# Tokens in two batches of 32 over four column quarters, with the first batch's queries ahead of the first gather

## The chip, the cores and the metric

One Trainium2 chip, all 8 cores, one launch. Each core runs the same program on its own 64 tokens and no core talks to another. The time is device microseconds of the slowest core; the number to compare is the median of the runs.

## What is computed

A decoder layer over 512 tokens and 16 meta tokens, model width 1024: a recurrent branch and a pooling branch are merged by gates, an output product and a layer norm follow, and then a product-key expert layer (8 heads, top 16 each) and a last layer norm. The part around the change:

```python
mix_out = merged @ w_out
h = layer_norm(ALPHA * h + mix_out, ln1_g, ln1_b)
q = (h @ w_q).reshape(N, 8, 2, 128)
s = einsum("nhpd,hpkd->nhpk", q, sub_keys)      # 128 keys for each half of a head
sv, si = top_k(s, 16); cv, ci = top_k(sum of all pairs of sv, 16)
ids = k1 * 128 + k2; wts = softmax(cv)          # 128 experts for each token
z = gelu(expert_u[ids] . h); ffn = sum(wts * z * expert_v[ids])
h = layer_norm(ALPHA * h + ffn, ln2_g, ln2_b)
```

Everything is float32. An expert's row of u and v together is 2048 numbers, 8 KB.

## The kernel before

**Up to the merged rows** the five engines run hand-written, in-order programs that are tied together by semaphores. Weights come through `ring`, a ring of 16 slots of 512 KB, in the order of `STREAM`; the SP queue issues them (L360), each as soon as the ring slot that it wants was used. The last 16 pieces are `wq`, the query weights. POOL's queue loads `wo`, the norm rows and the keys.

**Output product and norm.** 64 tokens by 1024 columns lie in one PSUM bank as two halves of 64 partitions by 512 columns. `halves` (L431) issues the same 64-column stationary twice, once for each half; the two run side by side in the array. The output product is 8 chunks of two such matmuls (L620). The norm's statistics of both halves are joined by one matmul with `pair` (L640); `xn` is transposed in four squares, and ACT and DVE apply gain and bias while they copy it to `h1t`.

**Queries** come in three pieces (`PIECES`, L645): round 0, round 1, rounds 2 and 3. A round is two heads (one in each half of the partitions), so a core has four rounds of 16 slots, 64 slots in all. For a piece, PE multiplies (L658), ACT copies `q`, PE transposes, ACT copies `qt`, PE makes the scores (L674). Behind the first piece PE also writes `h1` to both halves (L681), which ACT copies to `h1dup`.

**Retrieval and slots.** DVE's `retrieve(rd)` (L1278) finds the 16 experts of a round with top-8 searches; its first index goes out early, then seven, then eight. POOL issues one indirect DMA for each slot (L411): 128 rows of 8 KB, 1.05 MB, into one of 8 buffers `uv`. For slot j, DVE multiplies and sums `h1dup` with u (`hidden`, L1343), ACT takes the gelu (L961), DVE builds a diagonal matrix (`diagonal`, L1350) and PE adds weight times v to the sum in PSUM (L695, `v_used`). Slot j + 8 may be gathered when slot j is used. `retrieve(1)`, `retrieve(2)` and `retrieve(3)` stand in DVE's program ahead of slots 6, 22 and 38. The order on DVE is hidden(j), diagonal(j - 1), so slot 5 is used only behind hidden(6), and that stands behind `retrieve(1)`.

**End.** The last two slots come as separate u and v gathers (L418); then statistics, the last norm and two stores of 128 KB.

Of the kernel before, what the change touches and what calls it, by code (L numbers as in the profile page):

```python
# [28 lines left out]
P = 128  # L29
D = 1024  # L30
# [38 lines left out]
RING = 16  # L69
BUFS = 8  # L70


PIECES = ((0,), (1,), (2, 3))
# [8 lines left out]
WARM = (16, 1, 4, 8)  # L82

SPLIT_SLOTS = 2

# [3 lines left out]
def logits(fill):  # L89
# [11 lines left out]
          + [(f"q{n}", k) for n in range(len(PIECES)) for k in range(len(PIECES[n]) * C // 2)])  # L101
# [27 lines left out]
def layer(nc, xs_d, ln_d, par_d, ident_d, pair_d, sel_d, iota_d, poolw_d, wgr_d, wgl_d, wxp_d, wrnn_d,  # L129
# [19 lines left out]
    pair = place("pair", [P, P], F32)  # L149
# [7 lines left out]
    nmean = place("nmean", [P, 1], F32)  # L157
    ssq = place("ssq", [P, 1], F32)
    sdev = place("sdev", [P, NT], F32)
    rstd = place("rstd", [P, NT], F32)  # L160
    nstat = place("nstat", [P, 2, 10], F32)
    ln1_rows = place("ln1_rows", [P, P], F32)
    ln1_cols = place("ln1_cols", [P, 2, 2, HD // P], F32)
    pick = place("pick", [P, 2, OWN], F32)
    eps = place("eps", [P, 1], F32)

    htown = place("htown", [P, D], F32)
# [5 lines left out]
    yat = place("yat", [P, C, OWN], F32)  # L173
    tha = place("tha", [P, HD], F32)
    thb = place("thb", [P, HD], F32)

    xp = thb
    poolw = place("poolw", [P, POOL_GROUPS, P], F32)
    poolt = place("poolt", [P, POOL_GROUPS, OWN], F32)
    mixt = place("mixt", [P, POOL_GROUPS, OWN], F32)  # L180
# [11 lines left out]
    X = place("X", [P, C, SEQ], F32, r)  # L192
    at_a = r[0]
    A = place("A", [P, 4, SEQ], F32, r)
    at_m = [r[0]]
    M = place("M", [P, 4, SEQ], F32, r)
    squares = place("squares", [P, D], F32, [r[0]])
    at_late = [r[0] + 2 * SEQ * 4]
    RT = place("RT", [P, 4, SEQ], F32, r)
    at_later = [r[0] + 2 * SEQ * 4]  # L200
    IT = place("IT", [P, 4, SEQ], F32, r)
# [12 lines left out]
    assert at_x[0] <= at_a and at_m[0] <= at_a + 8 * SEQ * 4  # L214
# [42 lines left out]
    diag = place("diag", [P, 2, OWN], F32, r)  # L257
    r = [max(r[0], r_after_wo[0])]
    ln_rows = place("ln_rows", [P, 2, 2, HD], F32, r)
    keys = place("keys", [P, 2, D], F32, r)  # L260
    uv = place("uv", [P, BUFS, 2 * D], F32, r)

    with ExitStack() as ctx:
# [10 lines left out]
        pick_ready, cols_done, cols_ready, spread = sem("pick_ready"), sem("cols_done"), sem("cols_ready"), sem("spread")  # L274
        gain_ready, ln_zero = sem("gain_ready"), sem("ln_zero")
# [29 lines left out]
        first_done, out_ready, out_stored = sem("first_done"), sem("out_ready"), sem("out_stored")  # L305
# [5 lines left out]
        XP_BANK, POOLT_BANK, MIXT_BANK, YB_BANK, YA_BANK, O_BANK = 5, 5, 5, 5, 4, 3  # L311
        MGT_BANK, PST_BANK, H1T_BANK = (0, 1), (1, 2), (2, 0)
        Q_BANK, QT_BANK, S_BANK, F_BANK = (3, 0, 2), (4, 1, 3), (5, 6, 4), (7, 1)
        COLS_BANK, LN_BANK, DUP_BANK, WARM_BANK = 7, ((6, 7), (3, 0)), (1, 2), 2
        QUARTERS = HD // 2

        def ln1_column(i, k):
            half, j = k // (HD // P), k % (HD // P)
            return ln1_cols[:, half, i, j:j + 1]
# [19 lines left out]
        def _(sp):  # L339
            def source(name):  # L340
                kind, k = name
                rows = slice(k * P, (k + 1) * P)
                if kind == "rnn":
                    return wrnn_d[k]
                if kind == "xp":
                    return wxp_d[k]
                if kind[0] == "q":
                    return wq_d[k + sum(len(rounds) * C // 2 for rounds in PIECES[:int(kind[1])])]
# [24 lines left out]
            sp.dma_start(poolw[:, :, :], poolw_d).then_inc(pool_in, 16)  # L373
            for constant, source_d in ((pair, pair_d), (sel2, sel_d), (iota, iota_d)):
                sp.dma_start(constant[:, :], source_d).then_inc(const_in, 16)
# [3 lines left out]
            stream(STREAM[POS[("xp", 0)]:])  # L379
            sp.wait_ge(out_ready, 1)  # L380
            for half in range(2):
                sp.dma_start(out_d[:, half * HD:(half + 1) * HD], final[half * OWN:(half + 1) * OWN, :])\
                    .then_inc(out_stored, 16)
            sp.wait_ge(out_stored, 32)

        @block.gpsimd
        def _(pool):
# [7 lines left out]
            G.memset(ln_rows[:, :, :, :], 0.0).then_inc(ln_zero, 1)  # L395
            pool.wait_ge(ln_zero, 1)
            for half in range(2):
                G.dma_start(ln_rows[half * OWN:half * OWN + 1, :, :, :].rearrange("p n k d -> p (n k d)"),
                            ln_d[half:half + 1, :]).then_inc(ln_in, 16)
# [3 lines left out]
            for j in range(SLOTS):  # L403
                if j == 0:
                    pool.wait_ge(idx_ready, 1)
                if j == 1 or j and j % 8 == 0:
                    pool.wait_ge(idx_ready, j // 8 + 2)
                if j >= BUFS:
                    pool.wait_ge(v_used, j - BUFS + 1)
                if j < SLOTS - SPLIT_SLOTS:  # L410
                    G.indirect_dma_start(uv[:, j % BUFS, :], None, uv_d,  # L411
# [3 lines left out]
            for half in range(2):  # L415
                for i in range(SPLIT_SLOTS):
                    slot = (SLOTS - SPLIT_SLOTS + i) % BUFS
                    G.indirect_dma_start(uv[:, slot, half * D:(half + 1) * D], None, rows,  # L418
# [4 lines left out]
        def _(pe):  # L423
# [153 lines left out]
            pe.wait_ge(cols_ready, 1)  # L577
# [12 lines left out]
            for k in range(C):  # L590
                half = k // (C // 2)
                mm(ps[half * OWN:(half + 1) * OWN, O_BANK, (k % 4) * P:(k % 4 + 1) * P],
                   own_rows(k), alpha_ident[:, :], start=k % 4 == 0, stop=False)
# [26 lines left out]
            for k in OUT_ORDER:  # L620
                if k == 2:
                    pe.wait_ge(mgt_dve, 1)
                last = halves(O_BANK, merged_rows(k), wo[:, k, :], False, k == OUT_ORDER[-1])
            last.then_inc(o_done, 1)

            def norm_rows(n, i):

                for half in range(2):
                    at = half * OWN
                    last = mm(ps[at:at + OWN, LN_BANK[n][i], :], pick[:, half, :], ln_rows[:, n, i, :],  # L630
                              start=True, stop=True)
                last.then_inc(spread, 1)

            pe.wait_ge(ln_in, 32)
            pe.wait_ge(pick_ready, 2)
            norm_rows(0, 0)
            keep_warm(WARM[1], S_BANK[0])
            pe.wait_ge(const_in, 48)
            pe.wait_ge(pst_ready, 1)
            mm(ps[:, PST_BANK[0], 0:2], pair[:, :], nstat[:, 0, 0:2], start=True, stop=True).then_inc(pst_done, 1)  # L640
            norm_rows(0, 1)
            keep_warm(WARM[2], S_BANK[0])
            square_transposes(H1T_BANK, xn, h1t_done, ready=xn_ready)
            h1_rows = chunk_of(h1t)
# [815 lines left out]
```

## Time and profile before

| what | value |
|---|---|
| time, median of 3 runs | 371.92 us (371.29 to 372.68) |
| profiled execution, its own time | 372.6 us |
| its span on the slowest core (core 7) | 370.8 us |
| spans of the eight cores | 366.9 to 370.8 us |
| busy share PE, DVE, ACT, POOL | 72%, 66%, 32%, 22% |
| moved by DMA | 111.24 MB, mean 300 GB/s |
| of it the gathers, `wo` and the keys (queue 0) | 72.37 MB |

The busy shares are means over stages with different limits. The slice rows show PE near full for the first 130 us and DMA near full from about 90 us to the end. The rows below are from stretches and single instructions of core 7. The granted clock 1.00 is 2.4 GHz, 0.50 is 1.2 GHz. A float32 matmul shows as two records.

### The profile page before, as it was taken

The page shows a single profiled execution, that of the slowest core. Times are in us where ns is not written, and L with a number is a line of the kernel's source. Part 1 is how long each engine was busy: PE and PEld are TensorE (multiplying, and loading weights), DVE is VectorE, ACT ScalarE, POOL GpSimd, SP SyncE. Part 2 cuts the span into 40 slices and gives each one's busy share as a digit, 9 for nine tenths or more (in the row PEclk, how much of TensorE's full clock was granted, in tenths as well). Part 3 has the DMA queues.
Part 4 walks back from the last instruction along what each step waited for, and adds up shares of the span by engine and source line. Part 5 has one row for each costly group of instructions (what it writes and reads, how often), then busy time and mean ns, then how long its engine had stood idle before and what let it go on. Part 6 is the DMA issues. An engine that isn't in the chain of part 4 may idle for free.

```text
span 370.8 us, 4604 instructions; the slowest of 8 cores (366.9 to 370.8 us)
## 1 busy us (share of the span) xinstructions
PE 265.8 (72%) x1644; PEld 161.2 (43%) x1644; DVE 244.0 (66%) x604; ACT 117.9 (32%) x254; POOL 82.1 (22%) x82
## 2 busy tenths in 40 slices
PE   4779999999999999778508356245465185665972
PEld 4336899895987444424204122022121042222541
DVE  3798989486789935633998434895446974444464
ACT  3748438549779611204211000120001110000001
POOL 0000000000041100250605433215343064443400
PEclk9699999999999999996968755559555585555598
DMA  6999999964989999499999999999999999999991
GB/s 176 309 316 325 320 331 324 279 235 124 308 248 320 332 335 335 147 293 328 332 331 308 310 331 316 342 328 315 330 345 331 338 329 328 331 341 342 332 322 34
DMA packets 22343, 111.24 MB, mean 300 GB/s; under 512 B 2928, under 2 KB 3232, under 8 KB 14256
## 3 DMA queue, kind: packets, MB, share of 16 engines
q0 software_dynamic: 10864, 72.37, 59.1%
q1 hardware_dynamic: 11168, 38.46, 32.7%
q8 instruction: 13, 0.21, 0.2%
q10 hardware_dynamic: 288, 0.11, 0.1%
q14 instruction: 10, 0.08, 0.1%
HBM read 110.67 MB, written 0.26 MB: 299 GB/s over the span
## 4 chain that ended last, share of the span: by engine, by line
PE 39%; DMA 34%; DVE 12%; issue 7%; ACT 4%; SPq 2%; POOL 1%; POOLq 0%; DVEq 0%; ACTq 0%
DMA uv<-uv_d,idx 25%; PE ps L427 6%; PE ps L434 6%; PE ps L695 6%; PE ps L429 6%; PE ps L428 6%; DMA ring<-wgr_d 5%; PE ps L658 4%; DMA uv<-uv_d,last_idx 4%; DVE M L1136 1%; SPq L360 1%; PE ps L630 1%; PE ps L561 1%; PE ps L474 1%; PE ps L674 1%
## 5 line engine op out<-in xcount | busy, mean ns | idle before, releaser
L695 PE MATMUL ps<-uv,diag 128*64 128x256 f32 x512 | 99.8, 537 | 83.1 <-DVE diag L1350 77.5
L1343 DVE CUSTOM_DVE_ANT_0 junk<-h1dup,uv 128x1024 f32<-128x1024 f32 x64 | 78.4, 1226 | 65.1 <-DMA uv<-uv_d,idx 64.0
L695 PEld LDWEIGHTS ps<-uv,diag 128*64 128x64 f32 x512 | 43.0, 184 | 138.5 <-DVE diag L1350 110.6
L411 POOL DMA_INDIRECT uv<-uv_d,idx x62 | 69.9, 1128 | 147.8 <-PE ps L695 109.7
L961 ACT ACTIVATE gz<-z 128x1 f32<-128x1 f32 x64 | 12.9, 203 | 145.6 <-DVE z L1343 135.5
L427 PE MATMUL ps<-ht_hi,whi 128*128 128x256 f32 (+1 forms) x128 | 37.0, 289 | 0.0
L429 PE MATMUL ps<-ht_hi,wlo 128*128 128x256 f32 (+1 forms) x128 | 36.5, 285 | 0.0
L428 PE MATMUL ps<-ht_lo,whi 128*128 128x256 f32 (+1 forms) x128 | 36.3, 284 | 0.0
L392 POOL DMA_DIRECT2D wo<-wo_d x8 | 4.4, 575 | 103.8 <-PE ps L429 103.8
L434 PE MATMUL ps<-ring,ht 128*64 128x512 f32 x96 | 24.6, 640 | 2.6 <-DMA ring<-wgr_d 2.6
L427 PEld LDWEIGHTS ps<-ht_hi,whi 128*128 128x128 f32 x128 | 24.1, 188 | 3.2 <-issue 2.4
L428 PEld LDWEIGHTS ps<-ht_lo,whi 128*128 128x128 f32 x128 | 24.1, 188 | 0.0
L429 PEld LDWEIGHTS ps<-ht_hi,wlo 128*128 128x128 f32 x128 | 24.1, 188 | 0.0
L1350 DVE TENSOR_SCALAR diag<-sel,gz,wts 128x64 f32<-128x64 f32 x64 | 20.0, 313 | 3.6 <-ACT gz L961 3.6
L1100 DVE SCALAR_TENSOR_TENSOR X<-xrp,par,X 128x528 f32<-128x528 f32 x24 | 18.5, 769 | 0.8
L427 PE MATMUL ps<-xc_hi,whi 128*128 128x256 f32 (+1 forms) x64 | 18.5, 289 | 0.5 <-ACT RT L813 0.5
L429 PE MATMUL ps<-xc_hi,wlo 128*128 128x256 f32 (+1 forms) x64 | 18.2, 284 | 0.0
L428 PE MATMUL ps<-xc_lo,whi 128*128 128x256 f32 (+1 forms) x64 | 18.2, 284 | 0.0
L1000 DVE TENSOR_TENSOR wlo<-ring,whi 128x1024 fp32r<-128x1024 f32 x12 | 14.6, 1221 | 0.8 <-ACT whi L743 0.8
L658 PE MATMUL ps<-ring,h1t 128*64 128x256 f32 (+1 forms) x96 | 14.4, 452 | 0.0
L480 PE MATMUL ps<-ident 128*128 128x128 f32 x61 | 11.1, 341 | 3.4 <-DMA ident<-ident_d 3.4
L427 PEld LDWEIGHTS ps<-xc_hi,whi 128*128 128x128 f32 x64 | 12.0, 188 | 1.6 <-issue 0.8
(197 smaller groups left out, 373.0 us busy)
## 6 DMA issues: line engine op xcount, KB each, us to landing
ring<-wgl_d SPq DMA_DIRECT2D x16, 512.0 KB, 18.1
ring<-wq_d SPq DMA_DIRECT2D x16, 512.0 KB, 16.4
ring<-wrnn_d SPq DMA_DIRECT2D x12, 512.0 KB, 13.9
ring<-wgr_d SPq DMA_DIRECT2D x8, 512.0 KB, 16.4
ring<-wpa_d SPq DMA_DIRECT2D x8, 512.0 KB, 8.6
wo<-wo_d POOLq DMA_DIRECT2D x8, 512.0 KB, 10.8
ring<-wxp_d SPq DMA_DIRECT2D x4, 512.0 KB, 13.9
ring<-wpb_d SPq DMA_DIRECT2D x4, 512.0 KB, 5.0
```

What stands on the lines that cost most here:

```text
L411: G.indirect_dma_start(uv[:, j % BUFS, :], None, uv_d, bass.IndirectOffsetOnAxis(ap=idx[:, j:j + 1], axis=0))\
L427: mm(out, lhi, rhi, start=start, stop=False)
L428: mm(out, lhi, rlo, start=False, stop=False)
L429: return mm(out, llo, rhi, start=False, stop=stop)
L434: last = mm(ps[half * OWN:(half + 1) * OWN, bank, :], stationary, tile[:, half * HD:(half + 1) * HD], start=start, stop=stop)
L658: last = mm(ps[half * OWN:(half + 1) * OWN, Q_BANK[n], 0:width], h1_rows(k), ring[:, ring_slot(name), col:col + width], start=k == 0, stop ...
L695: last = mm(ps[half * OWN:(half + 1) * OWN, bank, 0:QUARTERS], diag[:, j % 2, :], uv[:, j % BUFS, at:at + QUARTERS], start=False, stop=j = ...
L961: S_.activation(gz[:, j:j + 1], z[:, j:j + 1], ACT.Gelu_apprx_tanh).then_inc(gz_ready, 1)
L1000: V.tensor_tensor(wlo[:, m % 2, :], ring[:, ring_slot(("rnn", m)), :], whi[:, m % 2, :].bitcast(F32), ALU.subtract).then_inc(rnn_split, 1)
L1100: ins = V.scalar_tensor_tensor(y, x[:, k:k + SEQ], w[k], y, ALU.mult, ALU.add)
L1343: V.tensor_tensor_reduce(junk[:, :], h1dup[:, :], uv[:, j % BUFS, 0:D], 1.0, 0.0, ALU.mult, ALU.add, z[:, j:j + 1]).then_inc(z_ready, 1)
L1350: V.tensor_scalar(diag[:, j % 2, :], sel2[:, :], gz[:, j:j + 1], wts[:, j:j + 1], ALU.mult, ALU.mult)\
```

## The change

The 64 tokens become two batches of 32. The 1024 columns become four quarters of 256 (`GC`), each on 32 partitions, so that one bank row-block holds a batch and `grouped` issues one 32-column stationary four times. A round is now four heads of 32 tokens: rounds 0 and 1 (slots 0 to 31) are batch 0, rounds 2 and 3 batch 1. A query product needs 8 pieces of `wq` rather than 4, in `QUERY_ORDER`. Batch 0's output product, norm, first query product and scores come first; batch 1's output product is laid in pieces between them. Batch 1's norm runs ahead of the slots, its query products and duplication stand ahead of slots 4 and 8 in PE's and in ACT's program. The statistics of four quarters are joined by four matmuls with `masks`. Batch 0's last norm and its store run at slots 33 to 35. The ring gets 20 slots, `diag` four buffers, and the last two `uv` buffers lie where `wo` was, so the gather of slot 6 waits for `o_done` 2. `yat`, `tha`, `thb`, `poolw` and `htown` share memory with other tiles, which brings three waits (`ya_ready` 3 on ACT, `mixt_done` on DVE, `tr_done` on SP).

The diff, cut to its core (PSUM banks, memory layout and replaced bodies left out):

```diff
-RING = 16
+RING = 20
-PIECES = ((0,), (1,), (2, 3))
+PIECES = ((0, 1), (2, 3))
+QUERY_ORDER = (0, 2, 4, 6, 1, 3, 5, 7)
-WARM = (16, 1, 4, 8)
+WARM = (16, 8)
...
+                if j == BUFS - LATE_BUFS:
+                    pool.wait_ge(o_done, 2)
...
+            def grouped(bank, stationary, moving, start, stop):
+                for g in range(GROUPS):
+                    last = mm(ps[g * BATCH:(g + 1) * BATCH, bank, 0:GC], stationary, moving[:, g * GC:(g + 1) * GC],
+                              start=start, stop=stop)
+                return last
...
+            def collected(n):
+                pe.wait_ge(pst_ready, n + 1)
+                for g in range(GROUPS):
+                    last = mm(ps[:, PST_BANK[n], 6 * g:6 * g + 6], masks[:, g, :], stats[:, n, 0:6], start=True, stop=True)
+                last.then_inc(pst_done, 1)
...
+            def duplicated(b):
                 for half in range(2):
+                    for g in (2 * half, 2 * half + 1):
+                        last = mm(ps[:, DUP_BANK[b][half], g % 2 * GC:(g % 2 + 1) * GC], masks[:, g, :], h1[:, b, :],
+                                  start=True, stop=True)
+                    last.then_inc(h1dup_done, 1)
...
+            output_product(0, OUT_ORDER).then_inc(o_done, 1)
+            output_product(1, OUT_ORDER[0:1])
+            pe.wait_ge(mask_ready, GROUPS)
+            collected(0)
+            output_product(1, OUT_ORDER[1:4])
+            normal_transposes(0)
+            query_product(0, 0)
+            output_product(1, OUT_ORDER[4:5])
+            query_transposes(0)
+            output_product(1, OUT_ORDER[5:6])
+            scores(0)
+            output_product(1, OUT_ORDER[6:8]).then_inc(o_done, 1)
...
+            norm_rows(0)
+            query_product(0, 1)
+            query_transposes(1)
+            scores(1)
+            pe.wait_ge(gb_ready, 1)
+            norm_rows(1)
+            pe.wait_ge(h1_ready, 1)
+            duplicated(0)
+            residual(0)
+            pe.wait_ge(gb_ready, 2)
+            collected(1)
+            pe.wait_ge(h1dup_ready, 2)
+            normal_transposes(1)
+            for j in range(SLOTS):
+                if j == 4:
+                    query_product(1, 0)
+                    query_transposes(2)
+                    pe.wait_ge(ce_ready, 1)
+                    scores(2)
+                if j == 8:
+                    query_product(1, 1)
+                    query_transposes(3)
+                    scores(3)
+                    pe.wait_ge(h1_ready, 2)
+                    duplicated(1)
+                    residual(1)
+                slot(j)
...
+            deviation_of(0)
+            even_chunks(0)
+            queries(0)
+            rows_kept(0)
+            queries(1)
+            rows_kept(1)
+            duplicates(0)
             weights_exp(0)
+            deviation_of(1)
+            even_chunks(1)
             for j in range(SLOTS):
+                if j == 4:
+                    queries(2)
+                if j == 8:
+                    queries(3)
+                    duplicates(1)
                 if j in RETRIEVE_AT:
                     weights_exp(RETRIEVE_AT[j])
                 act.wait_ge(z_ready, j + 1)
                 S_.activation(gz[:, j:j + 1], z[:, j:j + 1], ACT.Gelu_apprx_tanh).then_inc(gz_ready, 1)
...
+            def whole_stats(n, values):
+                V.bn_stats(stats[:, n, 0:6], values).then_inc(pst_ready, 1)
                 dve.wait_ge(pst_done, n + 1)
+                V.bn_aggr(nstat[:, n, 0:2], ps[:, PST_BANK[n], 0:6 * GROUPS]).then_inc(nvar_ready, 1)
...
             retrieve(0)
+            weighted(0)
             weigh(0)
+            normalised(1)
+            weighted(1)
             dve.wait_ge(h1dup_ready, 2)
             for j in range(SLOTS):
                 if j in RETRIEVE_AT:
                     retrieve(RETRIEVE_AT[j])
                     weigh(RETRIEVE_AT[j])
...
                 hidden(j)
                 if 0 < j < SLOTS - 1:
                     diagonal(j - 1)
```

## Rows read from the trace of the kernel before

**Rows 1.** Stretches: PE, PEld, DVE, ACT, POOL busy us, then clock, DMA share, GB/s
```profile
80.00:84.00 4.00, 4.00 (x36) 4.00 (x35) 3.86 (x5) 3.14 (x7) 0.00 (x0) 1.00 0.28 107
152.00:156.00 4.00, 3.92 (x34) 2.21 (x32) 3.62 (x21) 1.12 (x3) 1.35 (x2) 1.00 0.00 1
156.00:160.00 4.00, 3.13 (x22) 1.47 (x24) 3.77 (x18) 0.73 (x2) 3.19 (x4) 1.00 0.92 332
157.00:362.00 205.00, 119.04 (x612) 53.91 (x614) 124.72 (x351) 26.03 (x80) 72.10 (x64) 0.65 0.99 327
```
**Rows 2.** Instructions in order of time before the first gather (start, length, engine, line)
```profile
134.44 7.09 PE L434 MATMUL ps<-wo,gr 128*64 128x512 f32 x32
141.57 0.70 DVE L1218 BATCH_NORM_STATS2 stats<-ps 128x6 f32<-128x512 f32 x1 [6.70 <-PE ps L434]
142.64 0.35 PE L640 MATMUL ps<-nstat,pair 128*128 128x2 f32 x2
145.53 3.67 PE L658 MATMUL ps<-ring,h1t 128*64 128x256 f32 x32
149.25 0.38 ACT L940 ACTIVATE q<-ps 128x256 f32<-128x256 f32 x1 [2.89 <-PE ps L658]
150.59 0.66 PE L674 MATMUL ps<-keys,qt 128*64 128x128 f32 x8 [0.47 <-ACT qt L942]
151.37 0.50 DVE L1288 MAX8 sv<-ps 128x8 f32<-128x128 f32 x2 [3.35 <-PE ps L674]
```
**Rows 3.** Other prices, instructions in order of time
```profile
61.70 3.71 PE L561 MATMUL ps<-ring,pooled 128*64 128x128 f32 x64
132.36 0.97 PEld L603 LDWEIGHTS ps<-ident,thb 128*128 128x128 f32 x8 [0.81 <-DVE thb L1190]
132.36 1.16 PE L603 MATMUL ps<-ident,thb 128*128 128x128 f32 x8
152.34 1.08 ACT L946 ACTIVATE h1dup<-ps 128x512 f32<-128x512 f32 x2 [1.80 <-PE ps L681]
168.31 1.28 ACT L951 ACT_TABLE_LOAD   x1
```
**Rows 4.** Gathers issued by POOL: the 1st, 9th and 14th
```profile
153.22 1.01 POOL L411 DMA_INDIRECT uv<-uv_d,idx  x1 [30.94 <-DVE idx L1298]
178.70 1.75 POOL L411 DMA_INDIRECT uv<-uv_d,idx  x1 [14.84 <-PE ps L695]
196.49 1.01 POOL L411 DMA_INDIRECT uv<-uv_d,idx  x1 [10.87 <-PE ps L695]
```
**Rows 5.** DVE in order of time: start of `retrieve(1)`, and the first two slots behind it
```profile
182.55 0.49 DVE L1288 MAX8 sv<-ps 128x8 f32<-128x128 f32 x2
192.71 1.23 DVE L1343 CUSTOM_DVE_ANT_0 junk<-h1dup,uv 128x1024 f32<-128x1024 f32 x1
194.09 1.22 DVE L1343 CUSTOM_DVE_ANT_0 junk<-h1dup,uv 128x1024 f32<-128x1024 f32 x1
```
**Rows 6.** PE in order of time: slots, before and behind its idle stretch
```profile
178.20 1.08 PE L695 MATMUL ps<-uv,diag 128*64 128x256 f32 x8 [0.28 <-DVE diag L1350]
194.23 6.62 PE L695 MATMUL ps<-uv,diag 128*64 128x256 f32 x40 [10.45 <-DVE diag L1350]
209.93 1.97 PE L695 MATMUL ps<-uv,diag 128*64 128x256 f32 x8 [2.90 <-DVE diag L1350]
```
**Rows 7.** Stretches, columns as in rows 1: PE idle, and behind the idle
```profile
184.00:188.00 4.00, 0.00 (x0) 0.00 (x0) 3.66 (x21) 0.00 (x0) 1.34 (x2) 0.96 1.01 340
196.00:200.00 4.00, 3.95 (x28) 2.22 (x26) 4.00 (x10) 0.61 (x3) 2.55 (x3) 0.76 0.94 285
```
**Rows 8.** Chain of waits at the end: start, length, what
```profile
349.72 13.02 DMA uv<-uv_d,last_idx
362.87 0.67 PE ps L695 x4
366.74 0.75 DVE final L1381
```

More of the change, by code:

```diff
@@ L589, in _ @@
             pe.wait_ge(ri_evac, 4 * C)
[L590 to L593, printed above, removed]
+            for b in range(2):
+                for k in QUERY_ORDER:
+                    mm(ps[k // 2 * BATCH:(k // 2 + 1) * BATCH, O_BANK[b], k % 2 * P:(k % 2 + 1) * P],
+                       own_rows(k)[:, b * BATCH:(b + 1) * BATCH], alpha_ident[:, :], start=k % 2 == 0, stop=False)
             def merged_out(j):
@@ new lines, in normal_transposes, with query_product @@
+            def normal_transposes(b):
+                for j in range(2):
+                    pe.wait_ge(xn_ready, 2 * b + j + 1)
+                    nc.tensor.transpose(ps[:, H1T_BANK[b][j], 0:P], xn[:, b, j * P:(j + 1) * P], ident[:, :])\
+                        .then_inc(h1t_done, 1)
+            def query_product(b, n):
+                for k in QUERY_ORDER:
+                    if n == 0:
+                        pe.wait_ge(*((h1t_dve, b + 1) if k % 2 else (h1t_act, GROUPS * b + k // 2 + 1)))
+                    if b == 0:
+                        pe.wait_ge(*ring_full((f"q{n}", k)))
+                    last = grouped(Q_BANK[2 * b + n], h1t[:, b, k % 2, k // 2, :], ring[:, ring_slot((f"q{n}", k)), :],
+                                   k == QUERY_ORDER[0], k == QUERY_ORDER[-1])
+                last.then_inc(q_done, 1)
@@ new lines, in query_transposes, with scores @@
+            def query_transposes(rd):
+                pe.wait_ge(q_ready, rd + 1)
+                square_transposes((QT_BANK[rd],), q[:, rd % 2, :], qt_done, 0, 2)
+            def scores(rd):
+                pe.wait_ge(qt_ready, rd + 1)
+                pe.wait_ge(keys_in, 16)
+                for p in range(2):
+                    for g in range(GROUPS):
+                        key, query = (2 * g + p) * KEYS, p * P + g * BATCH
+                        last = mm(ps[g * BATCH:(g + 1) * BATCH, S_BANK[rd], p * KEYS:(p + 1) * KEYS],
+                                  qt[:, rd % 2, query:query + BATCH], keys[:, rd % 2, key:key + KEYS], start=True, stop=True)
+                last.then_inc(s_ready, 1)
@@ L689, in _, with residual, slot @@
+            def residual(b):
+                mm(ps[:, F_BANK[b], 0:GC], alpha_ident[:, :], h1[:, b, :], start=True, stop=False)
+            def slot(j):
                 pe.wait_ge(diag_ready, j + 1)
@@ L691, in _ @@
                     pe.wait_ge(last_v_in[j - SLOTS + SPLIT_SLOTS], 16)
-                for part, bank in enumerate(F_BANK):
-                    for half in range(2):
-                        at = D + half * HD + part * QUARTERS
-                        last = mm(ps[half * OWN:(half + 1) * OWN, bank, 0:QUARTERS], diag[:, j % 2, :],
-                                  uv[:, j % BUFS, at:at + QUARTERS], start=False, stop=j == SLOTS - 1)
-                    if part == 0 and j == SLOTS - 1:
-                        last.then_inc(first_done, 1)
@@ L936, in _ @@
[L936 to L947 removed]
+                S_.activation(nstat[:, n, 2:3], nstat[:, n, 1:2], ACT.Sqrt, bias=eps[:, 0:1]).then_inc(nsd_ready, 1)
@@ new lines, in rows_kept, with duplicates @@
+            def rows_kept(n):
+                act.wait_ge(spread, n + 1)
+                S_.activation(gb[:, n, :, :].rearrange("p i d -> p (i d)"), ps[:, LN_BANK, :], ACT.Copy).then_inc(gb_ready, 1)
+            def duplicates(b):
+                for half in range(2):
+                    act.wait_ge(h1dup_done, 2 * b + half + 1)
+                    S_.activation(h1dup[:, b, half * HD:(half + 1) * HD], ps[:, DUP_BANK[b][half], :], ACT.Copy)\
+                        .then_inc(h1dup_ready, 1)
```

392 lines of the change are left out of this document (179 added, 213 removed).

## Prediction

> **What bounds the kernel now.** I read the page's slices first, then stretches of 4 us, then the order of time around the first gather, then the chain of waits. Two resources take turns. Up to about 150 us the weights and PE's products run together, with a hole in the transfers at 80 to 84 us (share 0.28) that costs nothing, since PE is full there [rows 1]. From the first gather on the DMA engines are the bound: from 157 to 362 us their share is 0.99 at 327 GB/s, while PE is busy 119 and DVE 125 of 205 us [rows 1]. A gather is 128 rows of 8 KB, 1.05 MB, so 3.21 us at that rate. Between the two lies the only hole near the critical path: the last query weights have landed and no index is there yet, so the share is 0.00 in 152 to 156 us [rows 1]. POOL issued the first gather at 153.22 [rows 4], and as the share is 0.92 in the next stretch I put the first data at 156.0, 2.8 us behind the issue. 64 gathers of 3.21 us make 361.4; the last landed at 362.74 (349.72 + 13.02) [rows 8], so 1.3 us are lag and small dips. From there to the end of the span are 8.1 us.
>
> So the kernel ends at the first data, plus 64 transfers, plus the holes in which DMA has nothing to do. There are eight buffers, and that gives the question to ask of the change: when is the first gather issued, and when are slots used again, so that the next can be issued.
>
> **The first gather.** (a) The output product is 16 matmuls of 512 columns, two side by side, 7.09 us [rows 2]. After, it is 32 of 256 columns for batch 0. If four run side by side this is eight steps of 256 columns, as the first query product is now (16 of 256, two abreast, 3.67 us) [rows 2]: saved 3.4. That two run abreast is seen in the rows: 0.23 us each there, and 0.29 for a full-width one of only 128 columns (four in 1.16) [rows 3]. Four abreast no row shows. The instruction rate allows it: 64 matmul records and as many loads went through in 3.71 us [rows 3], 29 ns apiece, and the new product needs 128 in the same time. The bounds are nothing saved (two abreast) and 3.6; I take 3.4, since the tiles are as independent as the two are.
> (b) The statistics: DVE's first operation (0.70 [rows 2]) has half the columns and two small ones fall away, some 0.7 less in all; `collected` has eight full loads, 0.97 for eight [rows 3], where one small matmul took 0.35 [rows 2]; `xn` is half as wide, 0.3 less. The rest of batch 1's piece adds some 0.1. Together 0.2 less (bounds 0.6 less, 0.6 more).
> (c) The query product now makes four heads instead of two for half the tokens: 32 matmuls, again eight steps, 3.7 us, nothing saved.
> (d) A piece of batch 1's output product (0.46) stands beside each of ACT's copies (0.38) [rows 2], and the scores are eight matmuls in 0.66 to 0.9 us: 0.3 more (0 to 0.8).
> (e) The first index no longer waits for a cast: 0.2 less.
> Sum: 3.5 us earlier. POOL at 149.7, first data at 152.5. The query weights don't stand against it: with 20 ring slots up to four pieces more (1.6 us of transfer each) can go into the hole near 80 us. This gives nothing of its own, as the transfers have drained before the first gather in both kernels.
>
> **Up to the first slot.** `retrieve(0)` starts 3.5 earlier, at 147.9 (from 151.37) [rows 2]. A retrieval with its weights takes 192.71 - 182.55 = 10.2 us [rows 5], 9.5 without: 157.4. `weighted(0)` 0.8: 158.2. `duplicated(0)` is four full-width matmuls of 256 columns, twice the 1.16 us of four of 128 [rows 3], 2.1: 160.4. The last copy (half of 1.08), ACT's table load (1.28) [rows 3] and the exponential: 162.5. Weights 0.7: 163.2. Batch 1's norm now stands here on DVE, priced as the first one (141.57 to 145.53 [rows 2], with the odd chunks 4.2): 167.4. `weighted(1)`: hidden(0) at 168.2. A slot costs DVE 1.38 (194.09 - 192.71) [rows 5]; slot 0 is used at 172.0, 6.7 earlier than the 9th gather shows now (178.70) [rows 4]. DMA would run dry at 152.5 + 8 x 3.21 = 178.2. So far a gain.
>
> **The two insertions.** They are the part that the change adds. PE is nearly idle from 160 to 171, and after such a stretch the granted clock is 0.50: PE idle 10.45 us [rows 6], clock 0.96 in 184 to 188 and, once slots came at 194.23, 0.76 on the mean of 196 to 200 [rows 7], which is 0.5 up to 197.9. So the first 3.7 us of dense work run at half speed.
> Slot 3: 168.2 + 4 x 1.38 + 1.4 = 175.1, plus 1.1 at half clock (half of 1.97, four abreast [rows 6]): 176.2. Then `query_product(1, 0)`: 3.7 us at half speed do half of it, 1.85 the rest: 181.7. ACT's two copies with the transposes (149.25 to 150.59 [rows 2]): 183.1. What is queued behind: on ACT slot 4's gelu stands behind `queries(2)`, on DVE diagonal(4) waits for that gelu, and `retrieve(1)` stands behind diagonal(4). So retrieval starts at 183.6 and ends at 193.8, where in the kernel before PE had nothing to do with it. hidden(6), diagonal(5): 195.2, slot 5 used at 196.3, the 14th gather at 196.4. It is 0.1 us from where it is now (196.49) [rows 4], but DMA is 3.5 us ahead and dry at 152.5 + 13 x 3.21 = 194.2. From issue to data I take 2.5 (bounds 1.0 and the 2.8 above): data at 198.9, **a hole of 4.7**.
> Slot 7 at 199.1. `query_product(1, 1)` 5.5: 204.6. Copies and transposes 1.3, scores 0.9: 206.8. `duplicated(1)` 2.1: 208.9. Last copy, gelu, diagonal, slot 8: 1.7, 210.6. The 17th gather at 210.7, data at 213.2. The three in between were through at 198.9 + 9.6 = 208.5: **a second hole of 4.7**. From then on DVE (1.38) outruns the transfers (3.21) as now, and the retrievals at slots 22 and 38 are covered by eight buffers, as now. Batch 0's norm at slots 33 to 35 costs DVE and ACT some 4 us with two table loads; eight buffers are 25 us: nothing.
>
> **The end.** The last norm is over 256 columns (the last operation 0.75 [rows 8] halves, one statistic of 0.4 falls away, `collected` adds 0.7) and the stores go out on two queues: 1.0 less (0 to 1.7).
>
> **Other edits** are costed at nothing: DVE builds the masks while PE multiplies, POOL's memsets have 30 us idle ahead of the first gather [rows 4], the three new waits are on work that stands well ahead of them in its engine's program. Without their cover each costs under 1 us.
>
> **Sum:** 213.2 + 48 x 3.21 = 367.3, lag 1.3, end 7.1: span 375.7, against 370.8, 4.9 more (-3.5 + 4.7 + 4.7 - 1.0). On the profiled execution's 372.6 that is 377.5. The median shown lies 0.7 below it, so 371.9 + 4.9 = **376.8**.
>
> **Rivals.** *The clock is up in the insertions.* The products take 3.67 each and slots 0.65: 4.6 less, 372.2. For it: slots come every 1.38 us just ahead of both. Against: ten thin microseconds ahead of the first, DVE's retrieval ahead of the second, and such a stretch ended at half clock [rows 7]. 0.20.
> *DMA is never dry: faster.* Only the 3.5 and the 1.0 count: 367.4. It decides at the 17th gather, which must be issued by 152.5 + 16 x 3.21 - 2.5 = 201.4, 9.3 us before my time for it. The slack of the kernel before speaks for it, as a backlog of gathers bridges `retrieve(1)`; against it speak two insertions of 7 and 11 us that ACT and PE serve in order. 0.15.
> *Four abreast give less.* If they gain 3.2 over one, where two gain 2, products are 4.6 instead of 3.67: 1.9 before the first gather, 1.0 in each insertion, some 0.3 in the slots: 381.0. If only two run at once, the change doesn't do what it says, and it is over 390. 0.15 for both.
> The Trainium skill speaks here against the change ("TensorE: Matmul & The Clock Gate", measured speedup vs the span model): three column tiles gained 2.38 where three were hoped for. No run here shows it yet.
>
> **How the numbers follow.** My forecast has 0.50, the rivals 0.20, 0.15 and 0.15. By unknown costs alone the forecast reaches from 373 (issue to data 1.0 twice, (b) and (d) at their ends) to 380. The range goes on to 369.0, which takes in the clock rival and half of what lies towards the fast one, and to 382.0 for the packing. Within 0.5% (371.9, plus or minus 1.9) is about what a measurement of this kernel can tell from no change. Faster: 0.15 and a little of the clock rival, 0.17. Same: 0.19. Slower: 0.64.
>
> **What would show it.** Right: first gather near 149.7; DMA share clearly below 1 in a stretch about 195 to 199 and again about 208 to 213; POOL waiting for slot 8's release to near 210; ACT idle on PE's query product while DVE waits for a gelu; clock 0.5 at the start of both products. Wrong: the 17th gather issued before 202; a query product of four abreast over 4.5 us at clock 1.0; the output product over 4.5 us; or waits of the first products for late query weights.

## The result and the profile after

| | before | after |
|---|---|---|
| time, median | 372.33 us (371.29 to 373.35, 10 runs) | 380.84 us (379.74 to 382.71, 9 runs) |
| ratio, 95% interval | | 1.0231 (1.0210 to 1.0252) |
| profiled execution, its own time | 372.6 us | 382.86 us |
| its span, slowest core | 370.8 us (core 7) | 381.1 us (core 6) |
| first gather issued, mean of eight cores | 152.5 us | 148.8 us |
| 17th gather behind the first, median of cores | 45.2 us | 63.2 us |

The change makes the kernel 8.5 us slower; 4.9 was forecast. The spans of the two profiled executions differ by 10.3. All rows below are of core 6, the slowest after. On the chips of e9 to e12 most executions were disturbed on some cores (a lower clock and a longer span there), so for these kernels only undisturbed executions or cores are used.

The kernel after, instructions in order of time up to the first gather (start, length, engine, line), against [rows 2]:

```profile
135.59 4.09 PE L646 MATMUL ps<-wo,gr 128*32 128x256 f32 x72
139.31 0.43 DVE L1295 BATCH_NORM_STATS2 stats<-ps 128x6 f32<-128x256 f32 x1 [2.19 <-PE ps L646]
...
143.08 3.66 PE L646 MATMUL ps<-ring,h1t 128*32 128x256 f32 x64 [0.18 <-ACT h1t L1002]
...
148.87 0.50 DVE L1378 MAX8 sv<-ps 128x8 f32<-128x128 f32 x2 [5.24 <-PE ps L691]
...
150.51 1.01 POOL L433 DMA_INDIRECT uv<-uv_d,idx  x1 [25.97 <-DVE idx L1386]
```

From the output product's start to the statistics it is 3.72 us, where it was 7.13. The query product has 32 matmuls instead of 16 and takes 3.66 instead of 3.67. From the output product's start to the gather it is 14.92 against 18.78, 3.9 less. Core 6 started that product 1.15 later than core 7 did before, so only 2.7 are seen there.

The same, behind the first gather: ACT's late copy, then both insertions, against [rows 4 to 6]:

```profile
157.11 1.05 PE L699 MATMUL ps<-ln_rows,pick 128*32 128x256 f32 x16
...
163.35 0.60 ACT L1013 ACTIVATE gb<-ps 128x512 f32<-128x512 f32 x1 [6.76 <-remote]
...
173.15 1.22 DVE L1433 CUSTOM_DVE_ANT_0 junk<-h1dup,uv 128x1024 f32<-128x1024 f32 x1
...
177.91 1.40 POOL L433 DMA_INDIRECT uv<-uv_d,idx  x1 [16.31 <-PE ps L646]
...
181.01 4.44 PE L646 MATMUL ps<-ring,h1t 128*32 128x256 f32 x64
...
186.96 0.30 DVE L1440 TENSOR_SCALAR diag<-sel,gz,wts 128x32 f32<-128x32 f32 x1 [5.69 <-ACT gz L1044]
187.17 0.49 DVE L1378 MAX8 sv<-ps 128x8 f32<-128x128 f32 x2
...
198.83 1.08 PE L646 MATMUL ps<-uv,diag 128*32 128x256 f32 x8 [10.82 <-DVE diag L1440]
...
200.21 1.90 POOL L433 DMA_INDIRECT uv<-uv_d,idx  x1 [10.98 <-PE ps L646]
...
202.44 5.66 PE L646 MATMUL ps<-ring,h1t 128*32 128x256 f32 x64
...
213.22 0.64 PE L646 MATMUL ps<-uv,diag 128*32 128x256 f32 x8 [0.68 <-DVE diag L1440]
...
214.66 1.81 POOL L433 DMA_INDIRECT uv<-uv_d,idx  x1 [9.92 <-PE ps L646]
```

DVE waits 5.69 for the gelu of slot 4, which stands behind PE's query product on ACT, and only then begins `retrieve(1)`. The 14th gather goes out at 200.21, the 17th at 214.66 (before: 196.49 and 200.63 on core 7).

What the transfers do meanwhile, in stretches (columns as in rows 1):

```profile
153.00:154.00 1.00, 0.98 (x20) 0.33 (x12) 0.94 (x5) 0.00 (x0) 0.81 (x1) 1.00 0.77 188
...
180.00:181.00 1.00, 0.84 (x8) 0.40 (x12) 1.00 (x2) 0.00 (x0) 0.70 (x2) 0.50 0.18 74
181.00:182.00 1.00, 1.00 (x16) 0.51 (x12) 0.27 (x2) 0.00 (x0) 1.00 (x1) 0.50 0.51 115
...
198.00:199.00 1.00, 0.17 (x4) 0.17 (x8) 1.00 (x4) 0.20 (x1) 0.00 (x0) 0.50 0.43 180
203.00:204.00 1.00, 1.00 (x16) 0.46 (x12) 0.00 (x0) 0.00 (x0) 0.70 (x2) 0.50 0.00 0
204.00:205.00 1.00, 1.00 (x12) 0.39 (x8) 0.00 (x0) 0.00 (x0) 0.74 (x1) 0.50 0.92 262
214.00:215.00 1.00, 0.43 (x8) 0.16 (x8) 1.00 (x4) 0.20 (x1) 0.34 (x1) 1.00 0.33 123
...
218.00:219.00 1.00, 0.71 (x8) 0.20 (x8) 1.00 (x4) 0.20 (x1) 0.85 (x1) 0.50 0.64 197
157.00:374.00 217.00, 92.28 (x782) 31.83 (x774) 126.77 (x357) 34.86 (x95) 67.54 (x62) 0.59 0.93 305
```

First data at 153.2 (before: 156.2). Then three holes: 180.2 to 181.6, 198.4 to 204.1 and 214.4 to 218.4, together 11.1 us; the share over the whole stretch falls from 0.99 [rows 1] to 0.93. (An end within a stretch is read from its share.) The clock is 0.50 when both products start.

The chain of waits at the end, against [rows 8]:

```profile
360.22 13.27 DMA uv<-uv_d,last_idx
...
373.62 0.98 PE ps L646 x8
...
375.21 1.85 PE ps L662 x8
...
378.06 0.48 DVE final L1453
```

The last operation is shorter (0.48 for 0.75), but the statistics are eight full loads at half clock, 1.85 where one small product took 0.40. From landing to the end of the span it is 7.6 for 8.1.

### The profile page after: what moved, and what is told of

Its sections match the earlier page's. It is cut to its first block, busy times and chain, and to the rows that moved or that the text cites. A ratio compares the mean times of both kernels' runs of the same rounds, so it can differ in the third digit from the quotient of the medians.

```text
span 381.1 us, 5359 instructions; the slowest of 8 cores (371.2 to 381.1 us)
## 1 busy us (share of the span) xinstructions
PE 237.3 (62%) x1999; PEld 140.4 (37%) x1999; DVE 244.5 (64%) x610; ACT 125.0 (33%) x269; POOL 80.6 (21%) x90
## 4 chain that ended last, share of the span: by engine, by line
PE 35%; DMA 31%; DVE 14%; issue 7%; ACT 4%; POOL 4%; SPq 2%; another core or an unknown queue 2%; POOLq 0%; DVEq 0%; ACTq 0%
DMA uv<-uv_d,idx 22%; PE ps L646 9%; PE ps L449 6%; PE ps L451 5%; PE ps L450 5%; DMA ring<-wgr_d 5%; PE ps L456 4%; DMA uv<-uv_d,last_idx 3%; POOL uv L433 3%; DVE junk L1433 2%; DVE M L1220 1%; PE ps L662 1%; SPq L372 1%; PE ps L583 1%
## 5 line engine op out<-in xcount | busy, mean ns | idle before, releaser
L646 PE MATMUL ps<-uv,diag 128*32 128x256 f32 x512 | 65.0, 598 | 114.1 <-DVE diag L1440 112.1
L433 POOL DMA_INDIRECT uv<-uv_d,idx x62 | 66.4, 1070 | 158.7 <-PE ps L646 123.7
L646 PEld LDWEIGHTS ps<-uv,diag 128*32 128x32 f32 x512 | 12.5, 135 | 162.2 <-DVE diag L1440 158.6
L1044 ACT ACTIVATE gz<-z 128x1 f32<-128x1 f32 x64 | 12.7, 202 | 133.1 <-DVE z L1433 127.9
L1440 DVE TENSOR_SCALAR diag<-sel,gz,wts 128x32 f32<-128x32 f32 x64 | 19.1, 298 | 16.2 <-ACT gz L1044 16.1
L1184 DVE SCALAR_TENSOR_TENSOR X<-xrp,par,X 128x528 f32<-128x528 f32 x24 | 18.5, 769 | 0.8
L449 PE MATMUL ps<-xc_hi,whi 128*128 128x256 f32 (+1 forms) x64 | 18.5, 289 | 0.5 <-ACT RT L878 0.5
L646 PE MATMUL ps<-ring,h1t 128*32 128x256 f32 x256 | 17.4, 432 | 0.2 <-ACT h1t L1002 0.2
L808 ACT ACTIVATE whi<-ring 128x1024 fp32r<-128x1024 f32 x12 | 12.6, 1051 | 0.0
## 6 DMA issues: line engine op xcount, KB each, us to landing
ring<-wpb_d SPq DMA_DIRECT2D x4, 512.0 KB, 16.8
```

Of the source, the lines that this page charges most:

```text
L433: G.indirect_dma_start(uv[j % BUFS][:, :], None, uv_d, bass.IndirectOffsetOnAxis(ap=idx[:, j:j + 1], axis=0))\
L449: mm(out, lhi, rhi, start=start, stop=False)
L646: last = mm(ps[g * BATCH:(g + 1) * BATCH, bank, 0:GC], stationary, moving[:, g * GC:(g + 1) * GC], start=start, stop=stop)
L808: S_.activation(whi[:, m % 2, :], ring[:, ring_slot(("rnn", m)), :], ACT.Copy).then_inc(rnn_hi, 1)
L1044: S_.activation(gz[:, j:j + 1], z[:, j:j + 1], ACT.Gelu_apprx_tanh).then_inc(gz_ready, 1)
L1184: ins = V.scalar_tensor_tensor(y, x[:, k:k + SEQ], w[k], y, ALU.mult, ALU.add)
```

## The experiments

"Lost" is transfer time missed, worked out from stretches of 4 us: 4 times 0.99 less the share, summed over those whose share is below 0.99 (188 to 208 takes in the first hole, 208 to 248 the second). The last two columns are medians over the eight cores (for the two marked kernels over the six undisturbed ones). Ratios are to the kernel before on the same chip. Five chips were used: one for the first two rows, then one each for e1 to e4, e5 to e8, e9 to e11, and e12.

| kernel | ratio, interval | 17th gather behind 1st | lost 188 to 208 / 208 to 248 |
|---|---|---|---|
| before | 1 | 45.2 | 0.2 / 0.2 |
| after | 1.0231 (1.0210 to 1.0252) | 63.2 | 5.7 / 4.0 |
| e1 both late | 0.9943 (0.9918 to 0.9969) | 47.4 | 0.4 / 0.3 |
| e2 second late | 1.0134 (1.0099 to 1.0170) | 54.8 | 6.6 / 0.5 |
| e3 both at 8 | 1.0188 (1.0167 to 1.0210) | 62.2 | 0.7 / 9.0 |
| e4 PE kept warm | 1.0198 (1.0173 to 1.0223) | 61.3 | 3.5 / 4.8 |
| e5 before again | | 44.6 | 0.2 / 0.2 |
| e6 ACT padded | 1.0217 (1.0165 to 1.0268) | 62.1 | 5.3 / 4.0 |
| e7 norm late | 0.9907 (0.9871 to 0.9943) | 43.4 | 0.1 / 0.2 |
| e8 after again | 1.0243 (1.0198 to 1.0287) | 62.9 | 5.9 / 4.1 |
| e9 gelu first (six cores) | see text | 56.0 | 3.1 / 0.6 |
| e10 ring of 16 | see text | 62.3 | 6.0 / 3.6 |
| e11 gathers held | see text | 61.1 | 3.5 / 3.5 |
| e12 gelu first, second late (six cores) | see text | 47.0 | 0.4 / 0.3 |

**e1, both insertions late.** The same products, norm and first gather; only the slots at which PE and ACT serve batch 1's queries differ (the edit stands in both programs).

```diff
-                if j == 4:
+                if j == 14:
...
-                if j == 8:
+                if j == 26:
```

> The changed kernel with batch 1's two insertions moved: the first query product from slot 4 to slot 14, the second with the duplication from slot 8 to slot 26, in PE's and ACT's programs alike; all work is kept. Theory (the two insertions leave DMA without gathers): behind slot 14 DMA has gathers up to slot 22 in hand, so neither pause reaches it, both stretches of share near 0 close, and what is left is the first gather 3.6 us earlier and the shorter end: 367 to 369 us. Rival 1 (ACT's late copy of the norm rows on cores 4 to 7 costs its 5 us by itself): 372 or more. Rival 2 (gathers or four-abreast products are slower by themselves): 377 or more. The 17th gather should be issued near 196, against 209 to 215.

Ratio 0.9943: faster than before by 0.6%, and about 3% below the change. Both large holes are gone, here on core 1 (columns as in rows 1):

```profile
200.00:204.00 4.00, 3.14 (x24) 0.50 (x24) 3.98 (x9) 0.61 (x3) 3.19 (x4) 0.50 1.02 320
204.00:208.00 4.00, 1.50 (x12) 0.40 (x16) 1.45 (x3) 0.21 (x2) 2.45 (x3) 0.50 0.99 307
```

All that the change costs is in where the insertions stand. What is left is part of the gain ahead of the first gather: 2 us; 367 to 369 us (a ratio of 0.986 to 0.991) were expected.

**e2, the second insertion late** (first at 4, second at 26) **and e3, the first moved to the second** (both at 8). Each alters two of the four lines above, one in PE's program and one in ACT's.

> The changed kernel with only the second insertion moved, from slot 8 to slot 26; the first stays at slot 4. Theory: the hole that follows the second retrieval (about 200 us) stays, the one near 212 us goes: half of the way, 372 to 375 us. If only the first counts: near 380; if only the second counts: near 368.

> The changed kernel with the first insertion moved from slot 4 to slot 8, directly ahead of the second. Theory (what counts is the serial chain on ACT, PE and DVE up to slot 8, as all of it must be over before the 17th gather): the first hole shrinks and the second grows by as much, the 17th gather stays at 209 to 214 and the time at 379 to 382 us. Rival (each hole has its own cost, and the one behind the retrieval is the dear one): 374 to 377 us.

Stretches of core 1, first of e2, then of e3 (columns as in rows 1):

```profile
200.00:204.00 4.00, 1.47 (x12) 0.40 (x16) 3.90 (x11) 0.41 (x2) 0.39 (x1) 0.50 0.21 86
204.00:208.00 4.00, 3.11 (x28) 0.60 (x24) 4.00 (x10) 0.61 (x3) 3.46 (x3) 0.50 0.15 41
208.00:212.00 4.00, 2.98 (x24) 0.40 (x16) 2.87 (x7) 0.41 (x2) 3.19 (x4) 0.50 1.03 320
```

```profile
208.00:212.00 4.00, 3.37 (x58) 2.00 (x50) 0.00 (x0) 0.49 (x2) 0.00 (x0) 1.00 0.84 307
212.00:216.00 4.00, 3.00 (x26) 2.19 (x26) 0.33 (x2) 1.66 (x5) 0.00 (x0) 1.00 0.04 14
216.00:220.00 4.00, 1.92 (x24) 0.47 (x24) 4.00 (x9) 0.51 (x3) 2.26 (x2) 1.00 0.00 0
```

Each insertion has its own hole, and moving one moves or closes that hole. With the second at slot 26 its hole is gone (lost 0.5 for 4.0). With the first at slot 8 the hole at 188 to 208 is gone (0.7 for 5.7), but the two together make one of 9.0, and the ratio is only 0.4% below the change's (1.0188 for 1.0231, on another chip). By the ratios, e2 less e1 is 1.9%, 7 us for the first insertion, and the change less e2 is 1.0%, 3.6 us for the second. So e3 came as expected; e2 didn't, as the first costs more than half of the way (1.0134, some 377 us, for 372 to 375).

**e4, PE kept warm.** 28 dummy transposes on PE ahead of slot 0 and 70 ahead of slot 5, so that the clock is up in the products.

```diff
+                if j == 0:
+                    keep_warm(28, WARM_BANK)
+                if j == 5:
+                    keep_warm(70, WARM_BANK)
```

> The changed kernel with 28 dummy transposes ahead of slot 0 and 70 ahead of slot 5, in stretches where PE is idle, so that the clock is at 1.0 when the two insertions come. Theory (half clock costs 0.8 us in the first product, 2.0 in the second and 0.4 in each slot on the way): the 17th gather 3 us earlier, 377 to 378.5 us. If the clock has no part in it: 380.8.

PE on core 0, in order of time:

```profile
174.20 5.49 PE L502 MATMUL ps<-ident 128*128 128x128 f32 x28
...
183.30 4.18 PE L646 MATMUL ps<-ring,h1t 128*32 128x256 f32 x64
...
189.92 7.86 PE L502 MATMUL ps<-ident 128*128 128x128 f32 x70
```

1.0198 where the change has 1.0231 and 1.0243 on two other chips: 1 to 2 us less, which the intervals don't clear, and less than the 3 us expected. The filler isn't free (on core 0 it held slot 0 back to 179.6), and it reached the first product only in part: that took 3.64 on cores 4 to 7 and 4.2 to 4.7 on the others, the second 4.1 to 6.2. So what the clock costs in all stays open. It has a part in the first hole (lost 3.5 for 5.7), but isn't the whole of it: on cores 4 to 7, with the first product at full clock, 2.6 to 3.5 us were still lost at 188 to 208.

**e7, batch 1's norm behind slot 11 too.** Insertions at 16 and 26; `normalised(1)` and `weighted(1)` on DVE and `deviation_of(1)` and `even_chunks(1)` on ACT stand ahead of slot 12, `collected(1)` and `normal_transposes(1)` on PE ahead of slot 11.

```diff
-            normalised(1)
-            weighted(1)
             dve.wait_ge(h1dup_ready, 2)
             for j in range(SLOTS):
+                if j == 12:
+                    normalised(1)
+                    weighted(1)
```

> Built on the run with both insertions late: batch 1's norm, its chunks and weighted(1) are taken from ahead of slot 0 to slot 12 (PE's part ahead of slot 11), the first insertion from slot 14 to 16, the second stays at 26. Theory: with the holes gone the gathers follow one another at 3.2 us from the first, so the time is that of the first gather and the end; what is left of a hole in the run with both late (1.9 us at 176 to 184 us on a core whose ACT stalls, with the 9th gather 27.7 us behind the first against 25.7 that eight transfers take) goes, as hidden(0) comes some 6 us earlier: 9th gather 21 us behind the first. Ratio to the kernel before 0.985 to 0.993, against 0.994 for both late. Rival: cores without that stall already set the time, so nothing is gained: 0.994. On the other side: the norm at slot 12 stops the slots for 5 to 7 us while the backlog after retrieve(1) is not yet caught up, and a hole of some 3 us opens near 200 us: 1.00 to 1.005.

0.9907, 3.5 us faster than before. Core 6, stretches:

```profile
176.00:184.00 8.00, 4.32 (x32) 0.80 (x32) 6.32 (x14) 1.05 (x6) 3.18 (x3) 0.50 0.99 335
184.00:192.00 8.00, 1.08 (x8) 0.20 (x8) 7.13 (x34) 1.49 (x2) 3.06 (x3) 0.50 1.01 336
192.00:200.00 8.00, 2.17 (x16) 0.41 (x16) 7.66 (x25) 1.98 (x5) 1.21 (x1) 0.50 0.99 345
200.00:208.00 8.00, 6.13 (x40) 2.59 (x40) 5.00 (x13) 2.31 (x6) 5.85 (x6) 0.50 0.98 338
```

No hole is left, and the feared one behind slot 12 didn't come. The gathers run as in the kernel before (last behind first 192.7 against 192.1 in e5), so the gain is the earlier first gather (mean 154.5 against 157.3, but only 1.8 and 2.9 on the two latest cores, 6 and 7) and the end: on core 6 20.2 us from the last gather's issue to the end, 21.3 in e5. There the 1.0 of the forecast is found; in the change's own trace it was 0.5. (`collected` took 1.04 there and 1.85 here.)

**e5, before again, and e8, after again,** are the kernels unchanged, on the chip of e6 and e7.

> The kernel before, unchanged, for its trace on the same chip as the next three. In its first trace the 9th gather came 21.3 us behind the first on cores 0 to 3 and 23.9 to 25.5 behind it on cores 4 to 7, and on these ACT waited 2.7 us longer for the copy of the norm rows. If that belongs to the chip and not to the program, the cores on which it shows may be others here; whichever they are, they should be the same in this run and in the next three.

> The changed kernel, unchanged, as a reference on the same chip as the others. First measured at 1.023 times the kernel before; 1.02 to 1.026 is expected again, with the two holes in the transfers (about 3.5 us ahead of the 14th gather's data and 6 us ahead of the 17th's) on all cores, and the late copy of the norm rows on the same four cores on which the kernel before shows it here.

The holes come again with the same size. ACT's late copy does too, but on cores 0 to 3; on the first chip it was cores 4 to 7. Whether the kernel before has the same stall stays open. In its first trace ACT's copy of the norm rows waited 4.50 on core 7 and 1.80 on core 1, but there it follows PE's product, which itself came later and ran longer on core 7 (172.25, 2.81 us) than on core 1 (168.06, 1.94). The guess for e5 that the same cores would show it held only in part: core 1 had 3.41, cores 0, 2 and 3 the usual 1.80.

**e6, ACT padded, and e11, gathers held: what makes ACT late?** e6 has twelve more small activations near the start of ACT's program; e11 holds the second gather, and with it those behind it, until the copy is made (its edit is shown).

```diff
+                if j == 1:
+                    pool.wait_ge(gb_ready, 2)
```

> The changed kernel with twelve small activations on a scratch column put into ACT's program near its start, so that every later ACT instruction lies twelve instructions further on. Theory one: the late start of ACT's second copy of the norm rows (5 us behind PE on core 6, with no releaser on the core) is ACT waiting for its own instructions, which come in blocks behind the gathers. Then the late start falls on an instruction some twelve earlier (a query copy or before) or, if that block is now asked for ahead of the gathers, it is gone and hidden(0) comes about 3 us earlier on those cores. Theory two: it is the data or the semaphore of that copy: it stays at the same copy with 2.6 to 5 us. Time within 0.5% of the changed kernel's either way, 3 us less if gone.

> The changed kernel with the second gather, and with it all behind it, held back until ACT has copied the norm rows a second time. Theory: ACT's late copy (4 to 5 us behind the end of PE's product for it, 12.7 to 13.3 us behind the first gather whatever kernel and core) is made by the gathers, which fill the transfer queues at that time. Without gathers 2 to 8 it starts 1.6 us behind ACT's last work, within 0.2 us of PE's end, on all cores, and the gathers behind it are issued some 4 to 6 us later than in the changed kernel, so the time rises by about that less what the holes take up: 0 to 4 us more. Rival: it has to do with something else of these cores: the copy is late on four cores of one die as before, and the time rises by 8 us or more.

PE's product and ACT's second copy on core 1, of e8, e6 and e11 (cores 0 to 3 are those on which it is late on the chip of e8 and e6, and in e10 on the chip of e11):

```profile
157.85 1.05 PE L699 MATMUL ps<-ln_rows,pick 128*32 128x256 f32 x16
...
164.44 0.60 ACT L1013 ACTIVATE gb<-ps 128x512 f32<-128x512 f32 x1 [7.10 <-remote]
```

```profile
158.10 1.05 PE L699 MATMUL ps<-ln_rows,pick 128*32 128x256 f32 x16
...
164.68 0.60 ACT L1016 ACTIVATE gb<-ps 128x512 f32<-128x512 f32 x1 [7.09 <-remote]
```

```profile
152.67 1.05 PE L701 MATMUL ps<-ln_rows,pick 128*32 128x256 f32 x16
153.78 0.60 ACT L1015 ACTIVATE gb<-ps 128x512 f32<-128x512 f32 x1 [1.63 <-PE ps L701]
```

The pad moved nothing. Holding the gathers took the stall away on all eight cores: the copy starts 0.06 us behind PE's end, where it was some 5. So the gathers in flight cause it. ACT's copy of q ahead of it is late too on the same cores, by 1.3 us (its wait is 4.14 on core 1 of e8 and 2.86 on core 4), and in e11 that is gone as well (2.86). By what way they reach ACT stays open; that it is ACT's instruction fetch is not borne out, since a shift of twelve instructions left it at the same copy. e11 took 375.65 us in its one undisturbed run, 4.3 less than e10 on the same chip (mean of two, 379.9), against an expectation of 0 to 4 more: though seven gathers go out later, the 17th went out 3.4 us earlier (mean) on cores 0 to 3, those with the stall (0.7 later on the others). By this one run the end hangs on the chain of slots, not on the first transfers.

**e9, gelu first.** One line in ACT's program: the copies of the first insertion stand behind the gelus of slots 4 and 5.

```diff
-                if j == 4:
+                if j == 6:
                     queries(2)
```

> The changed kernel with one number altered: in ACT's program queries(2) stands behind the gelus of slots 4 and 5 (at j == 6) instead of ahead of slot 4's; PE's program is as it was. Theory: the first hole (5.7 us of missing transfer on core 6) comes from the order on ACT, as DVE's diagonal(4) waits for a gelu that stands behind the copies of PE's product, and retrieve(1) stands behind diagonal(4). With the gelus ahead, retrieve(1) runs beside the product, starts at about 183 instead of 187 us, and slot 5 is used some 4 to 5 us earlier; the first hole shrinks to 0 to 1.5 us, the second (about 4) stays: ratio to the kernel before 1.010 to 1.014 against 1.023 to 1.024. Rival: the hole is PE's product itself (4.4 us in front of slot 4), whatever ACT does: slot 5 no earlier, ratio unchanged at 1.023.

Core 6, in order of time:

```profile
174.97 5.33 PE L646 MATMUL ps<-ring,h1t 128*32 128x256 f32 x64
175.25 0.20 ACT L1044 ACTIVATE gz<-z 128x1 f32<-128x1 f32 x1 [1.18 <-DVE z L1433]
175.34 0.49 DVE L1378 MAX8 sv<-ps 128x8 f32<-128x128 f32 x2
...
188.39 1.90 POOL L433 DMA_INDIRECT uv<-uv_d,idx  x1 [4.32 <-PE ps L646]
```

`retrieve(1)` starts 0.4 us behind the start of PE's product instead of 6.2, and the 14th gather is issued 41.3 us behind the first, not 49.4. Lost in all: 5.3 on the six undisturbed cores (the second hole now lies between 201 and 210), 10.3 in e10 on the same chip. Undisturbed runs: 373.95 and 374.26 us against 379.54 and 380.33 for e10, 5.8 less. Against the one undisturbed run of the kernel before (368.36) this is 1.016, without an interval; 1.010 to 1.014 was expected. The order on ACT, not the length of PE's product, made the first hole.

**e12, both edits.** ACT's copies as in e9, the second insertion at slot 26.

> Two edits together: ACT's queries(2) behind the gelus of slots 4 and 5, and the second insertion at slot 26 instead of 8. Theory: the two holes are separate and each edit closes its own. The second insertion late alone gave 1.013 and left a hole of 5 to 7 us at 188 to 208 us; with the gelus ahead of the copies (in the trace of that edit alone the 14th gather came 5 us behind the 13th instead of 12) 4 to 5 us of it go: ratio to the kernel before 0.999 to 1.003, DMA share above 0.9 in all stretches from 208 us on. Rival: the backlog that the first edit wins is used up by PE, which still has the product in front of slot 4; the hole moves and does not close: 1.008 to 1.013.

On the six undisturbed cores the transfers lose 0.4 and 0.3, here core 1:

```profile
196.00:200.00 4.00, 2.72 (x24) 0.40 (x16) 2.18 (x6) 0.41 (x2) 3.17 (x4) 0.50 1.03 344
200.00:204.00 4.00, 1.08 (x8) 0.20 (x8) 1.78 (x4) 0.20 (x1) 2.90 (x2) 0.50 0.98 305
```

Cores 0 to 3 have spans of 360.0 to 363.1 us; in a run of the kernel before (372.7 us) they have 364.1 to 366.2. On these cores it is about 1% faster. The time of the slowest core is not shown to be: it was 375.54 us at the least, against 372.70 to 374.31 for the kernel before, and no ratio can be given beside the 0.999 to 1.003 expected. The two holes are separate, and with ACT's order mended an insertion can stay at slot 4.

**e10, a ring of 16.**

```diff
-RING = 20
+RING = 16
```

> The changed kernel with 16 ring slots as before instead of 20. Theory: the four slots are worth nothing, as the last query weights have landed well before the first gather in both kernels: same first gather within 0.5 us, ratio to the kernel before 1.02 to 1.026. Rival: the output and query products come so much earlier that the last pieces of the second product's weights are late with 16 slots: the first gather stays, but the second product ends 1 to 3 us later, and with it retrieve(1)'s scores; no change of time by more than 0.3%.

The rival is seen: on five of the cores (2 and 4 to 7) the second query product stops for late weights, here core 5:

```profile
150.78 0.64 PE L646 MATMUL ps<-ring,h1t 128*32 128x256 f32 x8 [0.25 <-DMA ring<-wq_d]
...
152.17 0.64 PE L646 MATMUL ps<-ring,h1t 128*32 128x256 f32 x8 [0.75 <-DMA ring<-wq_d]
```

The product takes 0.6 to 1.4 us longer for it, beside work that isn't critical; holes and 17th gather are as in the change. The ratio, 1.031 from one undisturbed run of the kernel before, is too weak to price it.

## Why the prediction was right and wrong

- **The bound** held: the first data come earlier, and two insertions open one hole each. e1, e2, e9 and e12 show it by closing them.
- **First gather.** The change gives 3.9 us (core 6) and 3.7 on the mean, for 3.5. Output product 3.4 for 3.4; statistics 0.2 for 0.2; query product 0; pieces and scores 0, where I had 0.3 more; cast 0.2. The tiles do run four abreast, so that rival is out. 32 matmuls four abreast take what 16 two abreast took (3.66 and 3.67). The Trainium skill ("TensorE: Matmul & The Clock Gate", measured speedup vs the span model) has 2.38 for three column tiles; a loss of that kind isn't seen here, and the measurement decides.
- **Up to slot 0: missed.** hidden(0) came at 173.15, not 168.2. Without the stall, on cores 0 to 3, it came 19.2 to 21.3 behind the first gather, for 18.5, so the sum itself was short by 0.7 to 2.8; with it, on cores 4 to 7, 22.5 to 23.0. (One of its terms is a slip, though a harmless one: twice 1.16 is 2.3 and not 2.1; `duplicated` took 1.99.) The rest is ACT's late copy, made by the gathers, 5 us late and 2 to 3 in effect. It turned the "dry at 178.2" that slot 0 was to stay ahead of into a small third hole of 1.4.
- **The insertions.** The mechanism was right in its order (ACT's gelu behind the copies, retrieval behind diagonal(4), PE's product in front of slot 8). The first product took 4.44, not 5.5 (4.4 to 5.6 on the eight cores); the second 5.66; from the second product's start to slot 8 10.8, for 11.5. The term that failed is **issue to data**: 200.21 to 204.1 is 3.9 and 214.66 to 218.4 is 3.7, for 2.5 with 2.8 as upper bound. The first hole is larger by it (5.7 for 4.7, though the 14th gather came 1.8 behind the point where the transfers ran dry, for 2.2). In the second it was made up: the 17th gather came 0.3 behind that point, for 2.2, and the hole is 4.0 for 4.7. That the second is so near is luck: the transfers ahead of it were slower and the insertion shorter than I had them.
- **The pace: mis-sized.** I took 3.21 us for each transfer. Between holes, 8, 5 and 3 transfers took 27.0, 16.8 and 10.3 us: 54.1 for 51.4. The last 48 took 155.1, as forecast (155.4). From first data to last landing I had 216.1 and it was 220.3: 1.7 by holes (11.1 for 9.4), 2.7 by pace, less 0.3 behind.
- **The end:** 0.5 for 1.0, with `collected` at half clock.
- **Rivals.** *Clock up*: the clock was 0.50 at both starts; e4, where it was up in the first product on half of the cores, gained 1 to 2 us, so the 4.6 are not tested in full. *Never dry*: it wanted the 17th gather by 201.4 and it came at 214.66; but in e7 and e12 it is what happens.
- **Sum.** In the profiled executions: first data 3.0 for 3.5, first data to last landing 13.8 more than before (220.3 against 206.5), end 0.5 less: 10.3. The median rose by 8.5. It lies in the range (369.0 to 382.0), near its upper end; the step that missed most is the time from first data to last landing, by 4.2.

## What to carry to other kernels

When a producer is moved in among consumers, list what stands behind its hand-over on every in-order engine: here one line on ACT, which put two cheap gelus behind a 4.4 us product of another engine, cost 5 us. A bound by transfers hides a stall only while the backlog lasts, so put insertions where the consumers have caught up (here slots 14 and 26), and price a refill as issue to data plus a slower start. An earlier start is worth its full size only if nothing behind it goes dry.

## What the runs showed of the hardware beyond that

- A gather issued when nothing is in flight brought its first data after 3.7 to 3.9 us in mid-kernel, and after 2.7 (change) and 3.0 (before) at the first gather. The issuing instruction was 1.8 to 1.9 us there and 1.0 at the first; as the 9th gather of the kernel before took 1.75 with transfers running [rows 4], that is not a mark of the refill.
- With the first gathers in flight, ACT began a copy 4.2 to 5.5 us after its input was done, on cores of one die; which die depended on the chip. On each such undisturbed core the copy began 12.7 to 13.3 us behind the first gather, in the change and in e1, e6, e7, e9 and e10 alike. Why is open.
- Four float32 matmuls with stationaries of 32 columns ran side by side as well as two with 64: 32 of 256 columns in 3.66 us at clock 1.0, where 16 took 3.67.
